# Feed-forward units on two PSUM banks instead of five

### What does this kernel compute?

```python
h2 = rmsnorm(x, norm2_g[l]) * (1.0 + sc2) + sh2
up = causal_dwconv(h2 @ ffn_up[l], ffn_conv_w[l], ffn_conv_b[l])   # 1024 -> 6144, 3 taps in time
g_ff, v_ff = jnp.split(up, 2, axis=-1)
x = x + gt2 * ((jax.nn.gelu(g_ff) * v_ff) @ ffn_down[l])           # 3072 -> 1024
```

### What was edited?

Three kinds of units, `ff_g`, `ff_v` and `ff_down`, leave the list of those that turn over all five banks, and take the two banks of `lin` in turn, as the units of the stage before them do. The order of the units stays. The count of the five-bank turn no longer contains the feed-forward, so the units behind it that still turn over five banks (`kr` to `p_out`) begin with bank 0 instead of bank 2.

```diff
-WIDE = ("ff_g", "ff_v", "ff_down", "kr", "cq", "ckv", "u", "pool", "pgate", "p_out")
+WIDE = ("kr", "cq", "ckv", "u", "pool", "pgate", "p_out")
 
 
 def bank_plan():
```

### Where does the old version spend its time?

The page is one execution under the profiler, slowest core; times in us unless marked ns, Lnnn a source line. Parts: engine busy times, 40 slices in busy tenths (PEclk is TensorE's granted clock), DMA queues, the critical chain, the costliest instruction groups (busy, mean ns, idle before and its releaser), DMA issues.

```text
span 1885.8 us, 19419 instructions
## 1 busy us (share of the span) xinstructions
PE 1770.4 (94%) x7336; PEld 1348.1 (71%) x7336; DVE 955.1 (51%) x1137; ACT 842.2 (45%) x1034; POOL 682.6 (36%) x322
## 2 busy tenths in 40 slices
PE   4999999998789999999998889999999999999997
PEld 2777777776568788788786778555578686786765
DVE  6567776666548829526423763344425252223432
ACT  3577667665234325323343321455534343233432
POOL 1333333322254445444452443211244242441424
PEclk7999999998889999999999999999999999999999
DMA  9233332331123223332231222111213131231302
GB/s 366 90 123 101 112 120 82 116 107 67 62 67 101 90 89 93 98 123 90 89 101 40 93 91 79 37 37 39 76 65 96 45 95 51 90 100 35 101 34 78
DMA packets 50349, 168.19 MB, mean 89 GB/s; under 512 B 5584, under 2 KB 10832, under 8 KB 49744
## 3 DMA queue, kind: packets, MB, share of 16 engines
q1 hardware_dynamic: 50256, 166.95, 27.0%
HBM read 164.83 MB, written 2.10 MB: 89 GB/s over the span
## 4 chain that ended last, share of the span: by engine, by line
PE 73%; DVE 21%; ACT 3%; issue 2%; POOL 1%; DMA 1%; SPq 0%; DVEq 0%; ACTq 0%
PE lin L511 14%; PE lin L513 14%; PE lin L512 14%; PE big L511 5%; PE big L512 5%; PE big L513 5%; PE big L817 2%; PE big L754 2%; PE big L753 2%; PE m_o L770 1%; PE big L809 1%; DVE scr L1213 1%; DVE cq_lo L1324 1%; DVE tmp L1375 1%; DVE scr L1320 1%
## 5 line engine op out<-in xcount | busy, mean ns | idle before, releaser
L478 POOL TENSOR_TENSOR w_lo<-raw,w_hi 128x1024 fp32r<-128x1024 f32 (+3 forms) x286 | 641.9, 2248 | 1153.9 <-ACT w_hi L852 1153.8
L511 PE MATMUL lin<-h_hi,w_hi 128*128 128x512 f32 x1072 | 432.8, 404 | 11.3 <-POOL w_lo L478 9.8
L513 PE MATMUL lin<-h_hi,w_lo 128*128 128x512 f32 x1072 | 419.5, 391 | 0.0
L512 PE MATMUL lin<-h_lo,w_hi 128*128 128x512 f32 x1072 | 418.7, 391 | 0.0
L852 ACT ACTIVATE w_hi<-raw 128x1024 fp32r<-128x1024 f32 (+3 forms) x286 | 277.7, 971 | 185.8 <-DVE x L1476 73.5
L511 PEld LDWEIGHTS lin<-h_hi,w_hi 128*128 128x128 f32 x1072 | 202.5, 189 | 66.8 <-POOL w_lo L478 18.2
L512 PEld LDWEIGHTS lin<-h_lo,w_hi 128*128 128x128 f32 x1072 | 202.5, 189 | 44.6 <-issue 4.8
L513 PEld LDWEIGHTS lin<-h_hi,w_lo 128*128 128x128 f32 x1072 | 201.9, 188 | 43.1
L511 PE MATMUL lin<-y_hi,w_hi 128*128 128x512 f32 x370 | 148.5, 401 | 18.8 <-DVE y_lo L1565 5.4
L512 PE MATMUL lin<-y_lo,w_hi 128*128 128x512 f32 x370 | 146.6, 396 | 0.0
L513 PE MATMUL lin<-y_hi,w_lo 128*128 128x512 f32 x370 | 146.2, 395 | 0.0
(11 more groups left out here) (283 smaller groups left out, 2546.5 us busy)
## 6 DMA issues: line engine op xcount, KB each, us to landing
raw<-weights SPq DMA_DIRECT2D x246, 512.0 KB, 3.6
ada_ring<-ada SPq DMA_DIRECT2D x32, 512.0 KB, 4.4
scr<-ada SPq DMA_DIRECT2D x16, 512.0 KB, 6.3
raw<-weights SPq DMA_DIRECT2D x16, 192.0 KB, 2.3
x<-x_t SPq DMA_DIRECT2D x2, 1024.0 KB, 6.4
out_t<-scr SPq DMA_DIRECT2D x8, 256.0 KB, 2.1
rgw<-rg_w SPq DMA_DIRECT2D x1, 1024.0 KB, 6.5
scr<-inv_counts SPq DMA_DIRECT2D x1, 1024.0 KB, 5.8
```

The lines of the kernel that those rows point to most:

```text
L478: nc.gpsimd.tensor_tensor(w_lo[:, s, 0:w], raw[:, s, 0:w], w_hi[:, s, 0:w].bitcast(F32), ALU.subtract).then_inc(w_split, 1)
L511: nc.tensor.matmul(psum_of(n), wh, hi(k), start=(k == 0), stop=False)
L512: nc.tensor.matmul(psum_of(n), wh, lo(k), start=False, stop=False)
L513: last = nc.tensor.matmul(psum_of(n), wl, hi(k), start=False, stop=(k == nk - 1))
```

### What were the times without the change?

| | us |
|---|---|
| median of 3 runs | 1887.61 (1887.12 to 1889.27) |
| profiled execution, own time | 1887.61 |
| its span in the profile | 1885.8 |
| PE busy | 1770.4 (94%) |
| VectorE (DVE) busy | 955.1 (51%) |
| ScalarE (ACT) busy | 842.2 (45%) |
| GpSimd (POOL) busy | 682.6 (36%) |

### Did it help?

Run time went up by 0.53%.

| | before | after |
|---|---|---|
| median, us (6 runs each) | 1887.36 (1884.76 to 1889.27) | 1897.49 (1894.63 to 1899.74) |
| ratio, 95% interval | | 1.0053 (1.0039 to 1.0066) |
| profiled execution, own time, us | 1887.61 | 1894.31 |
| its span, us | 1885.8 | 1892.5 |
| PE busy, us | 1770.4 | 1766.3 (93%) |

The kernel became 10.1 us slower by the medians.

What follows compares the result with a forecast made beforehand. The feed-forward runs at TensorE's pace, 10.9 us a channel block, with VectorE almost filling that during angles. Waits of about 3.5 and 3.4 us sum to 7 us, plus 1 us for the clock: 1895.6 us, range 1891.2 to 1901.

Steps and rivals of the forecast that it cites:

- 7 us of waits: Sum of TensorE's bank waits over the feed-forward stage: about 3.5 us in the first third, about 3.4 us in the second.
- 1 us for the clock: Added because the opening stall may bring one drop to slower matmuls, 0.63 instead of 0.39 us, costing about 1.5 us.
- The opening stall: At the first third's start, the unit after the opening pair waits for the first convolution's end: 1.9 us with the signal.
- The first angle waits: TensorE waits for VectorE's gate convolution to free a bank: 1.2 us at c = 3, some 0.8 us at c = 9.
- What follows them: Later angle blocks: TensorE and VectorE wait for each other, some tenths each block; thirds come to about 3.5 and 3.4 us.
- No loss without angles, and none behind the stage: The last third, without angles, has no stall, and the regrouped banks after the feed-forward stage cost nothing.
- The case for no slowdown: VectorE's casts meet less contention, angle waits vanish, only the opening stall stays: 1889.5 us; chance of same 0.11.

### Why was the prediction right in direction and range, and where its terms were off?

The main cause: with two banks, a unit of TensorE can start only when VectorE has read the unit two places before it, and VectorE, busy with the rotary angles beside the convolutions, is late for that in every second channel block. TensorE waited seven times for a bank, a net 9.45 us by the traces of the profiled pair (one of the waits took the place of 2.4 us of an older wait, for the last `y_lo` of the first third). With three banks the kernel took 1886.77 us, against 1886.64 us of the five-bank kernel beside it (ratio 0.9996, 0.9987 to 1.0005); with the angles left out, only the opening wait of 2.00 us remained of the seven in the trace, and two banks cost 3.9 us instead of 10.1 us, of which the traces put 2.26 us down to that wait and 1.58 us to a stretch at the lower clock. The prediction was 1895.6 us (1891.2 to 1901), the time 1897.49 us: 10.1 us of loss against 8 us forecast, 7 us of waits and 1 us for the clock. The waits, by the traces, cost 9.45 us. That the sum still came within 2 us is in part luck: the 1 us for the clock, which didn't come as forecast, made up for some of what the waits lacked.

- *The opening stall, put at 1.9 us.* Right in kind: the row shows 2.00 us of idle. It cost 2.26 us, because a row's idle time counts from the modelled end of the last matmul, while matmuls at full pace overlap: the last matmul of the pair started at 567.67, the next two at 570.07 and 570.37 us, which is 2.70 us for what takes 0.46 us at full pace. Each wait so costs some 0.25 us more than its row says; the second third checks it, with 0.99 + 1.06 + 1.76 us of idle, three times 0.25 us, and a measured shift of 4.60 us.
- *The first angle waits, put at 1.2 us (block 3) and 0.8 us (block 9).* They were 1.45 and 0.99 us, at the places that were named. That the first is still there, with TensorE already 2.26 us late, was not argued: it holds because VectorE, idle until the units of blocks 1 and 2 end, came 2.3 us late too (its convolution of block 2's value unit starts at 593.09 us, before at 589.52 us, 1.29 us of it from ahead of the stage).
- *What follows them, put at some tenths a block and at 3.5 and 3.4 us for the thirds.* This is the step that failed. The thirds cost 4.85 and 4.60 us. A wait doesn't shrink to some tenths; it comes back, at 1.06 to 1.76 us, every second block. VectorE's 11.1 us for a block with angles, which the forecast called almost TensorE's 10.9 us, is longer than that. After a wait TensorE is late, so VectorE stands idle for the next value unit (3.21 us ahead of the convolution at 616.54 us, where the kernel before ran all four taps of that block without a pause), does that block's product and angles late, and is late again for the block after. From wait to wait, 718.53, 741.63 and 765.40 us, two blocks took 23.1 and 23.8 us, where four units of 5.45 us take 21.8. The idle times of both engines alternate in one loop, and little of it lies in VectorE's shadow.
- *No loss without angles, and none behind the stage.* Right: the shift is 9.12 us where the last third begins and 9.13 us where its last product is split, and 7.55 us at its end and at the first `kr` read.
- *1 us for a fall of the clock after the opening stall.* It didn't come, and in the profiled pair the clock worked the other way. The granted clock stayed at 1.00 from 568 to 658 us. The execution before ran at the lower of the two levels, 1.2 instead of 2.4 GHz, for a stretch in each of two windows with down units (granted clock 0.96 and 0.97 in them, matmuls of 0.63 instead of 0.39 us), the one after had none there. This hid 3.2 us of the loss, and another 0.85 us fell away behind the stage, where the mean clock was 0.99 instead of 0.98: so the profiled executions lie 6.7 us apart (1.3 us came in ahead of the stage) and the medians 10.1 us. The length of a wait doesn't tell whether such a stretch follows: a wait of 1.79 us was followed by one before the change and in the two-bank kernel without angles, and waits of 2.00 and 2.19 us after the change and of 2.91 us on three banks were not. Without a trace an execution doesn't show where its clock fell, so the 0.7 us between 9.45 and 10.1 us, well inside the spread of the runs (1894.63 to 1899.74 us), stay open.
- *The case for no slowdown, that VectorE's casts would meet less contention at other times and the angle waits vanish.* The waits didn't vanish, though VectorE did get faster. Its busy time fell from 955.1 to 944.1 us, nearly all of it in the angle pieces, whose rows fell from 48.7 to 38.0 us in all; one of them, before and then after:

```profile
L1428 DVE TENSOR_SCALAR tmp<-tmp 128x512 f32<-128x512 f32 x4 | 8.1, 2014 | 0.1
```

```profile
L1428 DVE TENSOR_SCALAR tmp<-tmp 128x512 f32<-128x512 f32 x4 | 3.9, 977 | 0.1
```

The casts to `y_hi` took 41.4 us in all both times. So the loss is lateness at the bank, and not longer work on VectorE. The convolutions that hold the bank aren't the part that varies; the trace after the change (min/median/max in ns) has them constant, and the cast to `y_hi` anywhere between 426 and 2509 ns:

```profile
L1467 DVE CAST y_hi<-tmp x24: 426/2502/2509, 572.9 to 923.8; 128x512 fp32r<-128x512 f32 x24
L1458 DVE SCALAR_TENSOR_TENSOR scr<-lin,par,scr x96: 748/749/754, 568.4 to 922.3; 128x511 f32<-128x511 f32 x48, 128x510 f32<-128x510 f32 x48
```

The Trainium skill, "GPSIMD Engine Reference", section "1. Specifications", says that GpSimd shares SBUF interfaces with VectorE and contends with those of its instructions that run in a two-port mode or have two SBUF inputs. By that, the cast can be held up by GpSimd's splitting of weights, if it runs in such a mode, and a convolution, with one of its two inputs in PSUM, isn't among those with two SBUF inputs; the two rows above agree, with 426 to 2509 ns and 748 to 754 ns. In the trace after the change the 15 casts of 2.49 us or more each lay beside a split on GpSimd for 2.2 us, the nine of 0.43 us for at most 0.09 us.

### What carries over to other kernels?

The number of banks that a pipeline needs is a matter of lateness in the busiest blocks, not of mean load (VectorE was busy for 51% of the span): here two would have sufficed only if the last reader of a unit always ended before the next unit's matmuls did, and one more bank gave back all of the 10 us. To judge it, compare for each unit the end of the reader's row with the start of the unit that will take the bank over, at the reader's busiest blocks, at the first units of the stage, and at each border between stages where the order of turns jumps. The Trainium skill, "Perfetto Trace Analysis", section "Optimization Strategy", says of the same gap repeating on an engine that should be saturated that there may not be enough SBUF or PSUM for the next tile; the bank waits every 23 us are such gaps, and three banks removed them.

### What did the runs show that was not expected?

A wait that the trace puts down to "issue" can be a bank wait: the ones of 1.71 us in the changed kernel and of 3.78 us with the down units alone on two banks each ended 0.1 us after a convolution's last tap. And moving one kind of unit to another turn can put a unit right behind the one that held the same bank: with the down units alone on two banks this happened twice, with waits of 3.78 and 1.00 us, and the kernel took 3.3 us longer.
